# Two accumulation banks for the transposed probabilities, three for the linear blocks

**Profile.** One profiled execution on the slowest core, in us unless ns is written; L12 is line 12 of the kernel. 1 busy time (PEld: TensorE's weight loads), 2 busy tenths in 40 slices (PEclk: granted clock), 3 DMA queues, 4 the chain that ended last, 5 costly groups with the idle time before them and its releaser, 6 DMA issues.

```text
span 1711.3 us, 32343 instructions
## 1 busy us (share of the span) xinstructions
PE 1652.8 (97%) x13722; PEld 1609.8 (94%) x13722; DVE 1163.4 (68%) x1714; ACT 875.0 (51%) x1316; POOL 53.5 (3%) x61
## 2 busy tenths in 40 slices
PE   8999999999999999999999999998999899999997
PEld 8998899989999989989998999998899789999997
DVE  6578678647665776867874866666566545867776
ACT  4444553546444554555355554446655445465555
POOL 3310000000000010000000000000000000000000
PEclk9999999999999999999999999999999999999999
DMA  9854366535556464435653456564535243545562
GB/s 329 251 189 148 125 208 236 195 112 197 197 175 207 162 238 157 152 124 201 236 216 102 180 188 202 181 202 137 197 124 187 99 165 132 185 148 187 184 207 89
DMA packets 82512, 305.93 MB, mean 179 GB/s; under 512 B 10656, under 2 KB 10784, under 8 KB 80192
## 3 DMA queue, kind: packets, MB, share of 16 engines
q1 hardware_dynamic: 76720, 279.44, 48.7%
q0 software_dynamic: 5648, 24.41, 4.5%
HBM read 300.59 MB, written 6.29 MB: 179 GB/s over the span
## 4 chain that ended last, share of the span: by engine, by line
PE 85%; DVE 9%; ACT 3%; issue 2%; DMA 1%; SPq 0%; ACTq 0%; DVEq 0%
PE general L596 54%; PE general L600 13%; PE scores L638 5%; DVE weights_lo L1451 3%; PE attention_out L638 2%; PE probs_transposed L638 2%; PE scores L714 2%; PE attention_out L774 2%; ACT weights_hi L1074 1%; PE probs_transposed L733 1%; PE scores L796 1%; PE attention_out L816 1%; PE probs_transposed L600 1%; DMA attention_area<-in_mem 1%; DVE softmax_stats L1613 0%
## 5 line engine op out<-in xcount | busy, mean ns | idle before, releaser
L1451 DVE TENSOR_TENSOR weights_lo<-raw_weights,weights_hi 128x1024 fp32r<-128x1024 f32 x525 | 637.8, 1231 | 414.8 <-ACT weights_hi L1074 413.1
L1074 ACT ACTIVATE weights_hi<-raw_weights 128x1024 fp32r<-128x1024 f32 x525 | 552.7, 1057 | 402.7 <-PE general L596 219.5
L596 PE MATMUL general<-xT_hi_part,weights_hi 128*128 128x256 f32 x2432 | 685.5, 282 | 13.3 <-ACT z_tok L1212 7.4
L596 PE MATMUL general<-xT_lo_part,weights_hi 128*128 128x256 f32 x2432 | 677.8, 279 | 0.0
L596 PE MATMUL general<-xT_hi_part,weights_lo 128*128 128x256 f32 x2432 | 677.7, 279 | 0.0
L596 PEld LDWEIGHTS general<-xT_hi_part,weights_hi 128*128 128x128 f32 x2432 | 462.0, 190 | 21.9 <-issue 8.5
L596 PEld LDWEIGHTS general<-xT_lo_part,weights_hi 128*128 128x128 f32 x2432 | 460.9, 189 | 0.5
L596 PEld LDWEIGHTS general<-xT_hi_part,weights_lo 128*128 128x128 f32 x2432 | 460.7, 189 | 0.0
L1765 DVE SCALAR_TENSOR_TENSOR exp_ring<-general,param_cols,exp_ring 128x255 f32<-128x255 f32 (+1 forms) x176 | 76.7, 477 | 46.4 <-ACT exp_ring L1241 44.9
L1118 ACT ACTIVATE exp_ring<-exp_ring,softmax_stats 128x256 f32<-128x256 f32 (+3 forms) x56 | 29.3, 525 | 101.6 <-DVE softmax_stats L1618 101.6
L1241 ACT ACTIVATE exp_ring<-general,param_cols 128x256 f32<-128x256 f32 x88 | 45.0, 562 | 70.0 <-PE general L596 70.0
(11 more groups left out here) (292 smaller groups left out, 3000.5 us busy)
## 6 DMA issues: line engine op xcount, KB each, us to landing
raw_weights<-in_stream SPq DMA_DIRECT2D x525, 512.0 KB, 4.2
attention_area<-in_ln_rows POOLq DMA_DIRECT2D x9, 1024.0 KB, 5.0
bias_scratch<-in_rpb POOLq DMA_DIRECT2D x32, 96.0 KB, 10.9
attention_area<-bias_scratch POOLq DMA_DIRECT2D x2, 1536.0 KB, 7.7
memT_hi<-memT_scratch POOLq DMA_DIRECT2D x2, 1024.0 KB, 6.0
memT_lo<-memT_scratch POOLq DMA_DIRECT2D x2, 1024.0 KB, 9.3
z_tok<-in_x SPq DMA_DIRECT2D x1, 1024.0 KB, 5.0
attention_area<-in_mem SPq DMA_DIRECT2D x1, 1024.0 KB, 9.8
```

The costliest lines, as they stand in the source:

```text
L596: ins = nc.tensor.matmul(ps[b][0:m, half * T:half * T + T], w[wk][:, half * m:half * m + m], x[xk_], start=first, stop=last, skip_group_ch ...
L1074: nc.scalar.activation(hi_half(h), raw_half(h), ACT.Copy).then_inc(*hi_done.more())
L1451: nc.vector.tensor_tensor(lo_half(h), raw_half(h), hi_half(h).bitcast(F32), ALU.subtract).then_inc(*lo_done.more())
```

**Timings so far.**

- time, median of 3 (lowest to highest): 1714.64 us (1712.99 to 1717.8)
- the profiled execution: time / span: 1713.08 us / 1711.3 us
- TensorE busy: 1652.8 us (97%)
- VectorE busy: 1163.4 us (68%)
- ScalarE busy: 875.0 us (51%)
- mean granted TensorE clock: 0.989
- chain that ended last, share of TensorE / VectorE / ScalarE: 85% / 9% / 3%

**Computes.**

```python
def hybrid_mixer(x, ...):            # first kind, twice
    proj = x @ w_in
    ya = rms_norm(diff_attention(qa, ka, va, lam, pos), subln_g) * (1.0 - lam_init)
    yb = neighbourhood_attention(qb, kb, vb, rpb)
    yc = gb * dwconv(gc * hc, sc_conv_w)
    g = sigmoid(gates)
    merged = g[0] * (ya @ w_branch[0]) + g[1] * (yb @ w_branch[1]) + g[2] * (yc @ w_branch[2])
    return merged @ w_mix_out
# then memory_cross_attention and conv_ffn, a layer_norm after each of the three

def _layer(x, mem, positions, ...):  # second kind, once
    proj = _rms_norm(x, g_pre_mix) @ w_in
    y_mla = _mla(...)                # 8 heads, causal, rotated parts
    y_dil = _dilated_mixture(...)    # 4 heads x 3 groups, one softmax over the three groups
    y_mem = _mem_attention(...)      # 4 heads over 256 memory rows
    ...
```

**Change tried.** There are three general banks in place of four. The bank that they give up becomes a second one for transposed probabilities, and transposes take the two in turn, so that one waits for the copy of the one before the last. In ScalarE's program the square roots for the first branch's norm move from step 2 of the neighbourhood attention to step 1, right behind the transposed probabilities of that step; TensorE sums their squares in its step 1 as before. The fifth bank index still names the first transposition bank.

```diff
-        ps = [ctx.enter_context(nc.psum_tensor(f"general{b}", [P, 512], F32)) for b in range(4)]
+        ps = [ctx.enter_context(nc.psum_tensor(f"general{b}", [P, 512], F32)) for b in range(3)]
         sc = [ctx.enter_context(nc.psum_tensor(f"scores{b}", [P, 512], F32)) for b in range(2)]
-        tp = ctx.enter_context(nc.psum_tensor("probs_transposed", [P, 512], F32))
+        tps = [ctx.enter_context(nc.psum_tensor(f"probs_transposed{b}", [P, 512], F32)) for b in range(2)]
+        tp = tps[0]
         po = ctx.enter_context(nc.psum_tensor("attention_out", [P, 512], F32))
         down = [sc[0], sc[1], tp, po]
-        ps.append(tp)
+        ps += [tps[1], tp]
...
-                    b = state["bank"] % 4
+                    b = state["bank"] % 3
...
-                    if n > 0:
-                        pe.wait_ge(*pT_ready.at(n - 1))
+                    if n > 1:
+                        pe.wait_ge(*pT_ready.at(n - 2))
...
-                            ins = nc.tensor.transpose(tp[:, kt * T + t * P:kt * T + t * P + P],
+                            ins = nc.tensor.transpose(tps[n % 2][:, kt * T + t * P:kt * T + t * P + P],
...
-                        nc.scalar.activation(pT[:, slot * 512:slot * 512 + T], tp[:, 0:T], ACT.Copy)
+                        nc.scalar.activation(pT[:, slot * 512:slot * 512 + T], tps[n % 2][:, 0:T], ACT.Copy)
...
-                attention("na", na_fillers, {0: ya_squares, 2: ya_roots})
+                attention("na", na_fillers, {0: ya_squares, 1: ya_roots})
```

More of the change, by code:

```diff
@@ L1139, in probs_out @@
                     if name in ("mla", "dil"):
-                        nc.scalar.activation(pT[:, slot * 512:slot * 512 + T], tp[:, 0:T], ACT.Copy)
-                        ins = nc.scalar.activation(pT[:, slot * 512 + 384:slot * 512 + 512], tp[:, 384:512], ACT.Copy)
+                        nc.scalar.activation(pT[:, slot * 512:slot * 512 + T], tps[n % 2][:, 0:T], ACT.Copy)
+                        ins = nc.scalar.activation(pT[:, slot * 512 + 384:slot * 512 + 512], tps[n % 2][:, 384:512], ACT.Copy)
                     else:
-                        ins = nc.scalar.activation(pT[:, slot * 512:slot * 512 + 512], tp[:, :], ACT.Copy)
+                        ins = nc.scalar.activation(pT[:, slot * 512:slot * 512 + 512], tps[n % 2][:, :], ACT.Copy)
                     ins.then_inc(*pT_ready.more())
```

**Outcome.** The edit cost 0.76% of the run time.

The changed kernel took 1726.5 us (median of 8 runs, 1721.2 to 1731.5) against 1715.0 us for the kernel before: a ratio of 1.0076, 95% interval 1.0062 to 1.0090. By this ratio the change costs 13.0 us (11.5 us between the medians). The profiled execution has a span of 1727.8 us and a mean granted TensorE clock, as a share of full speed, of 0.985 (1711.3 us and 0.989 before).

What follows compares the result with a forecast made beforehand. The prediction took TensorE, busy for 97% of the span, to bound the kernel. It summed 1714.6 - 5 + 21 to about 1731 us and expected 1730 us, between 1719 and 1740.

Steps and rivals of the forecast that it cites:

- TensorE sets the end, so a wait counts nearly in full: Whole kernel: TensorE is busy for 97% of the span, so its added or removed waits change the time nearly one for one.
- The norms: five at 2 us, two more at 1.2 us, 12 us: Transposes after norms: the fourth group waits for the first bank; five norms cost 10 us, two last about 1.2 us each.
- The rotations: 6 us: At the rotations the next block waits for one reading more: 2.1 us in three places, 6 us added.
- the compressed projections: 1.2 us: At the compressed projections the missing fourth linear bank adds a wait of about 1.2 us.
- The second memory: At the second memory the missing fourth linear bank adds about 1.2 us.
- The second transposition bank: 5 us off: Dilated heads, three parts turned in a row: two banks remove 5 us of 6.2 us waiting for ScalarE's copies.
- The earlier roots free no wait that sets the end: First branch's square roots: moving them only keeps their two banks from blocking the gates; no TensorE wait is theirs.
- the losses, forecast at 21 us: Missing fourth linear bank: five norms 10 us, rotations 6 us, compressed projections, second memory and two last norms 5 us.
- The forecast's other side: ScalarE and VectorE run ahead during new waits, which cost under 3 us in all: 1711 us; faster was given 7%.

**Why the forecast of 1730 us came close, and where it was wrong.**

The main cause of the slower kernel is the missing fourth linear bank (of those that linear blocks, rotations and transposes after a norm share) where short fills stand in a row (a fill is what TensorE writes into a bank before it is read), above all after the norms: with a fourth bank given back to the transposes after the norms alone, the kernel took 1707.7 us in place of 1726.5 us, 17.5 us by the ratios to the kernel before. In the changed kernel the last four of 16 transposes wait at eight norms, 20.0 us in all, until VectorE has made the low part of the first bank's contents, the step with which the kernel releases the bank.

- *TensorE sets the end, so a wait counts nearly in full.* Right in direction, too small in size. At five of the eight norms the wait was followed by a stretch in which TensorE's granted clock was half, and so cost more than its length. The forecast counted waits alone.
- *The norms: five at 2 us, two more at 1.2 us, 12 us.* The mechanism was right, the term mis-sized: seven of eight waits were 2.6 to 3.0 us, as at the one norm that it had looked at, and the embedding's norm was not counted. The forecast also took the bank to be read until VectorE had made both parts. At the first layer's first norm ScalarE had read it about 1.5 us before TensorE went on; that part of the 2.6 us is the kernel's late release, which no run changed. The waits came to 15.0 us, net of what had stood at the blocks behind before, and with the clock the term measured 17.5 us.
- *The rotations: 6 us; the compressed projections: 1.2 us.* Also right in kind. The rotations' waits grew by 4.3 us only, and the new wait behind the compressed projections was 2.3 us; with the lower clock behind them their stretches became 9.4 us and 4.7 us longer between one execution with four linear banks and one with three. No run isolates these terms, so their cost stays open within that. The second memory, also taken for 1.2 us, hardly moved: its waits went from 2.3 to 2.7 us.
- *The second transposition bank: 5 us off.* It held. With one bank for all turns the changed kernel took 1732.3 us, so the second is worth about 7 us; the dilated heads' wait went from 6.2 to 2.4 us.
- *The earlier roots free no wait that sets the end.* This step was wrong, and it was the largest error. TensorE's longest entry in the kernel before, 7.4 us in two waits, was a gate block's wait for ScalarE's roots. The rows that the forecast went by did not hold it. The buffer that the entry names is written by norms too; only its line number names the roots. With the roots moved and nothing else, the kernel took 1699.6 us against 1712.7 us, 13.4 us faster: 7.4 us of waiting, about 4 us of half clock behind it, and some 2 us that are not placed.

So the sum came near by luck, by two errors that cancel: a gain of 13 us was missed, and the losses, forecast at 21 us, were 33 us. The forecast's other side, stalls made up for behind the wait, did not happen: TensorE was full after each wait and had nothing to gain back from.

**What to carry to other kernels.**

How many accumulation banks this kernel needs is set by its short fills in a row, not by its long blocks: count the fills that follow each other faster than a bank is released, and give those places a bank that is idle there. Look also at which instruction releases a bank, which may be a later one than the last that reads it. Read the line of a waiting row's releaser before giving it a meaning; a shared buffer's name is no evidence of who wrote it. When TensorE sets the end and waits for some 2 to 3 us or longer, look at the granted clock behind the wait, because the wait's price includes it.

**What the runs showed of the hardware.**

The wait's second price had not been expected. TensorE's granted clock was 1.00, the upper of its two levels (2.4 GHz), up to a wait, and after waits of 2.6 to 3.7 us it was 0.50, the lower level (1.2 GHz), for a stretch in which TensorE was busy again, and then 1.00: at both waits for the roots in the kernel before, and in the changed kernel's profile behind five of the eight waits at the norms (at four of them a 10 us stretch shows 0.83). It was not found behind the 1.2 us wait, nor behind two of 2.6 us, of which this is one:

```profile
874.00:876.00 2.00, 0.00 (x0) 0.00 (x0) 1.97 (x3) 2.00 (x5) 0.00 (x0) 1.00 1.06 285
876.00:878.00 2.00, 1.74 (x15) 1.74 (x16) 1.93 (x5) 1.64 (x4) 0.00 (x0) 1.00 0.73 268
```

In the kernel before, a wait of 1.45 us at the third layer's rotations was followed by 0.50 as well, so the wait's length alone does not decide, and what does is not shown here. At half clock 11 matmuls started in 2 us, at full clock 20. The Trainium skill, page "TensorE: Matmul & The Clock Gate", Part 1, says that a gate sets the clock by how busy the array has been lately; the trace agrees, with 0.50 behind the 3.68 us wait and 1.00 in the same place once the wait is gone. The mean clock of the runs follows: 0.9925 with the roots alone, 0.9891 before, 0.9871 in the changed kernel.
